# Zero-padded rotary rows in latent attention, and token rows kept in plain column order for the experts

### What is the reference?

```python
def moe_ffn(h, router_w, router_bias, w_gu, w_down, sh_gu, sh_down):
    s = jax.nn.sigmoid(h @ router_w)
    # 8 of 64 experts are picked per token; w are their weights, order sorts the picks by expert
    y = lax.ragged_dot(h[tok], w_gu, sizes)
    g, u = jnp.split(y, 2, axis=-1)
    y = lax.ragged_dot(jax.nn.silu(g) * u, w_down, sizes)
    ...
def mla_mixer(...):
    # q, k: 8 heads, each 128 plain + 64 rotary columns; the rotary key is one for all heads
    s = jnp.einsum('bqhd,bkhd->bhqk', q, k)
    p = jax.nn.softmax(s, axis=-1)
    return jnp.einsum('bhqk,bkhd->bqhd', p, v)
...
for i in range(2):          # layer 0: retention, layer 1: latent attention (mla_mixer)
    x = x + g * mixer(modulate(rmsnorm(x, norm_mix[i]), shift, scale))
    f_in = modulate(rmsnorm(x, norm_ffn[i]), shift, scale)
    x = x + g * moe_ffn(f_in)
```

### What does the change do?

`norm_modulate` now adds the shift in place and in plain column order, so the copy of the scaled row (`scaled_x`), the write that permuted its columns, and one wait of VectorE go. The rows in DRAM are then in plain order too. The permutation moves to TensorE: each of the eight transposes reads as its stationary operand 128 columns that lie four elements (16 bytes) apart, where it read 128 adjacent ones; so both in `norm_modulate` for the experts and in every block of the expert loop. In `attention` the turned rotary queries and keys get 128 partitions in place of 64; two memsets of VectorE clear the upper 64 partitions, TensorE waits for them once, and the rotary matmul runs over 128 rows.

```diff
--- before.py
+++ after.py
@@ -222,6 +222,13 @@
 
 
 
+HK = KD // 2
+
+
+def by_rows(x):
+    return x.rearrange("q (s p k) -> q s k p", s=2, p=P)
+
+
 def norm_modulate(k, ident, layer, which, norm_w, mod_dram, tiles, x_sb, hT, hT_lo=None, x_dram=None, h_dram=None, prefetch=(), by_row=False):
 
 
@@ -242,7 +249,6 @@
         root = k.sb(ctx, "root", [P, T])
         rinv = k.sb(ctx, "rinv", [P, T])
         h = k.sb(ctx, "h", [P, 2, D])
-        scaled_x = k.sb(ctx, "scaled_x", [P, D]) if by_row else None
         turned = k.ps(ctx, "turned", [P, 2, D])
         x_in, scale_in, shift_in = [k.sem("ctx_in"), k.sem("x_in")], k.sem("scale_in"), k.sem("shift_in")
         squares, ms_ready, root_ready, rinv_ready = k.sem("squares"), k.sem("ms_ready"), k.sem("root_ready"), k.sem("rinv_ready")
@@ -312,18 +318,12 @@
                     dve.wait_ge(h_turned, i - 1)
                     if h_dram is not None:
                         dve.wait_ge(h_out[i % 2], 16 * (i // 2))
-                plain = scaled_x[:] if by_row else h[:, i % 2]
+                plain = h[:, i % 2]
                 dve.scalar_tensor_tensor(plain, x_sb[:, t], rinv[:, t:t + 1], scale[:, s], ALU.mult, ALU.mult).then_inc(scaled, 1)
                 dve.wait_ge(scaled, i + 1)
                 if i == 0:
                     dve.wait_ge(shift_in, 16 * len(streams))
-                if by_row:
-                    dve.tensor_tensor(h[:, i % 2].rearrange("q (s k p) -> q s p k", s=2, p=P), plain.rearrange("q (s p k) -> q s p k", s=2, p=P),
-                                      shift[:, s].rearrange("q (s p k) -> q s p k", s=2, p=P), ALU.add).then_inc(h_ready, 1)
-                else:
-                    dve.tensor_tensor(plain, plain, shift[:, s], ALU.add).then_inc(h_ready, 1)
-                if by_row:
-                    dve.wait_ge(h_ready, i + 1)
+                dve.tensor_tensor(plain, plain, shift[:, s], ALU.add).then_inc(h_ready, 1)
                 if hT_lo is not None and i:
                     split(i - 1)
             if hT_lo is not None:
@@ -336,7 +336,8 @@
                 if i >= 2:
                     pe.wait_ge(hT_ready if hT_lo is None else lo_ready, i - 1)
                 for kk in range(KD):
-                    mm = pe.transpose(turned[:, i % 2, kk * P:(kk + 1) * P], h[:, i % 2, kk * P:(kk + 1) * P], ident[:])
+                    cols = by_rows(h[:, i % 2])[:, kk // HK, kk % HK] if by_row else h[:, i % 2, kk * P:(kk + 1) * P]
+                    mm = pe.transpose(turned[:, i % 2, kk * P:(kk + 1) * P], cols, ident[:])
                 mm.then_inc(h_turned, 1)
 
 
@@ -1372,7 +1373,7 @@
                 if not first:
                     pe.wait_ge(xT_ready, 2 * i + j)
                 for kk in range(KD):
-                    mm = pe.transpose(turn_ps[:, kk * P:(kk + 1) * P], rows[:, j, kk * P:(kk + 1) * P], ident[:])
+                    mm = pe.transpose(turn_ps[:, kk * P:(kk + 1) * P], by_rows(rows[:, j])[:, kk // HK, kk % HK], ident[:])
                 mm.then_inc(turned, 1)
 
             def gate_up(i, j):
@@ -2013,7 +2014,7 @@
         qn, qr = k.sb(ctx, "qn", [P, 2, TL, NOPE]), k.sb(ctx, "qr", [P, 2, TL, ROPE])
         qx, qt = k.sb(ctx, "qx", [P, TL, ROPE]), k.sb(ctx, "qt", [P, TL, ROPE])
         kn, vh = k.sb(ctx, "kn", [P, 2, T, NOPE]), k.sb(ctx, "vh", [P, 2, T, MV])
-        qnT, qrT = k.sb(ctx, "qnT", [P, 2, SEQ]), k.sb(ctx, "qrT", [ROPE, 2, SEQ])
+        qnT, qrT = k.sb(ctx, "qnT", [P, 2, SEQ]), k.sb(ctx, "qrT", [P, 2, SEQ])
         knT = k.sb(ctx, "knT", [P, 2, NK])
         top, ntop = k.sb(ctx, "top", [P, 2]), k.sb(ctx, "ntop", [P, 2])
         total, inv = k.sb(ctx, "total", [P, 2]), k.sb(ctx, "inv", [P, 2])
@@ -2025,7 +2026,7 @@
         out_ps = bank[:, 6]
         head_ps = bank[:, 7]
         rows_in = k.sem("rows_in")
-        passed = k.sem("passed")
+        passed, padded = k.sem("passed"), k.sem("padded")
         step, staged, head_turned, head_out = k.sem("step"), k.sem("staged"), k.sem("head_turned"), k.sem("head_out")
         values_staged, first_staged, first_step = k.sem("values_staged"), k.sem("first_staged"), k.sem("first_step")
         scored, top_ready, exp_ready, probs_ready, probs_turned, probsT_ready = (
@@ -2135,7 +2136,7 @@
                 pe.wait_ge(exp_ready, units(h, t) - 2)
                 for lo, hi in ((0, NC), (NC, NK)):
                     pe.matmul(score_ps[t % 2][:, lo:hi], qnT[:, j, t * P:(t + 1) * P], knT[:, j, lo:hi], start=True, stop=False)
-                    mm = pe.matmul(score_ps[t % 2][:, lo:hi], qrT[:, j, t * P:(t + 1) * P], krT[0:ROPE, lo:hi], start=False, stop=True)
+                    mm = pe.matmul(score_ps[t % 2][:, lo:hi], qrT[:, j, t * P:(t + 1) * P], krT[:, lo:hi], start=False, stop=True)
                 mm.then_inc(scored, 1)
 
             def turn_probs(i, j, t):
@@ -2177,6 +2178,7 @@
 
             for r in range(R):
                 turn_head(0, 0, r, first=True)
+            pe.wait_ge(padded, 2)
             scores(0, 0, 0)
             last = MH // 2 - 1
             with pe.Fori(0, last) as i:
@@ -2203,7 +2205,7 @@
                 elif r == 2:
                     act.activation(knT[:, j, NC:NK], head_ps[:, 0:NK - NC], ACT.Copy).then_inc(head_out, 1)
                 else:
-                    act.activation(qrT[:, j], head_ps[0:ROPE], ACT.Copy, scale=float(QK) ** -0.5).then_inc(head_out, 1)
+                    act.activation(qrT[0:ROPE, j], head_ps[0:ROPE], ACT.Copy, scale=float(QK) ** -0.5).then_inc(head_out, 1)
 
             def exps(i, j, t):
                 h = 2 * i + j
@@ -2281,6 +2283,8 @@
                 ins.then_inc(first_step, 1)
                 dve.wait_ge(first_step, made[0])
 
+            dve.memset(krT[ROPE:P], 0.0).then_inc(padded, 1)
+            dve.memset(qrT[ROPE:P], 0.0).then_inc(padded, 1)
             dve.wait_ge(rows_in, 80)
             stage(dve, then, 0, 0)
             dve.sem_inc(first_staged, 1)
@@ -2294,7 +2298,7 @@
     with ExitStack() as ctx:
         oT = k.sb(ctx, "oT", [P, MH, SEQ])
         with ExitStack() as heads:
-            krT = k.sb(heads, "krT", [ROPE, T * P])
+            krT = k.sb(heads, "krT", [P, T * P])
             rq, rk = k.sb(heads, "rq", [P, TL, MH, 2]), k.sb(heads, "rk", [P, T, MH])
             qaT = k.sb(heads, "qaT", [P, QR // P, SEQ])
             kvaT = k.sb(heads, "kvaT", [P, KVR // P, T * P])
```

### What does the profiler show before the change?

One profiled execution on the slowest core, in us unless ns is written; L12 is line 12 of the kernel. 1 busy time (PEld: TensorE's weight loads), 2 busy tenths in 40 slices (PEclk: granted clock), 3 DMA queues, 4 the chain that ended last, 5 costly groups with the idle time before them and its releaser, 6 DMA issues. The chain is left out here.

```text
span 3427.1 us, 43820 instructions
## 1 busy us (share of the span) xinstructions
PE 2993.3 (87%) x14952; PEld 2290.1 (67%) x14952; DVE 2187.0 (64%) x2532; ACT 1639.2 (48%) x1917; POOL 889.6 (26%) x737
## 2 busy tenths in 40 slices
PE   6999999989978869999999956868878799999991
PEld 2986969869656548777777744324455587777771
DVE  3553644536332669888988867332236798888896
ACT  2222222222121238877878746123322688778881
POOL 0000000000000013566555530023200335666650
PEclk7999999999989789999999988879987899999996
DMA  5441522414051339999999966100023699999995
GB/s 180 133 124 53 152 80 89 129 47 143 25 203 59 116 143 377 388 368 381 390 383 382 387 255 242 52 5 0 0 72 148 252 388 354 366 375 371 353 349 234
DMA packets 200085, 732.49 MB, mean 214 GB/s; under 512 B 34700, under 2 KB 81078, under 8 KB 140838
## 3 DMA queue, kind: packets, MB, share of 16 engines
q1 hardware_dynamic: 142712, 633.64, 50.1%
q0 software_dynamic: 44016, 88.98, 6.8%
q10 hardware_dynamic: 13248, 8.39, 0.8%
HBM read 708.77 MB, written 89.21 MB: 233 GB/s over the span
## 5 line engine op out<-in xcount | busy, mean ns | idle before, releaser
L1488 DVE TENSOR_TENSOR gu_lo<-raw_gu,gu_hi 128x2048 fp32r<-128x2048 f32 x288 | 659.7, 2292 | 120.9 <-ACT gu_hi L1430 119.0
L1430 ACT ACTIVATE gu_hi<-raw_gu 128x2048 fp32r<-128x2048 f32 x288 | 551.6, 1917 | 236.9 <-DMA raw_gu<-in_exp_w_gu 214.9
L80 PE MATMUL bank<-gu_hi,xT_hi 128*128 128x512 f32 x1152 | 469.7, 408 | 6.6 <-DVE gu_lo L1488 6.5
L80 PE MATMUL bank<-w_hi,hT_hi 128*128 128x256 f32 x1536 | 444.5, 289 | 17.1 <-issue 9.8
L81 PE MATMUL bank<-gu_lo,xT_hi 128*128 128x512 f32 x1152 | 456.5, 396 | 0.0
L82 PE MATMUL bank<-gu_hi,xT_lo 128*128 128x512 f32 x1152 | 456.3, 396 | 0.0
L82 PE MATMUL bank<-w_hi,hT_lo 128*128 128x256 f32 x1536 | 438.3, 285 | 0.0
L81 PE MATMUL bank<-w_lo,hT_hi 128*128 128x256 f32 x1536 | 435.8, 284 | 0.0
L1331 POOL DMA_INDIRECT rows<-h,from_row x144 | 334.3, 2322 | 122.8 <-POOL from_row L1328 121.9
L1492 DVE TENSOR_TENSOR down_lo<-raw_down,down_hi 128x2048 fp32r<-128x2048 f32 x144 | 330.2, 2293 | 37.0 <-ACT down_hi L1434 24.2
L1343 POOL DMA_INDIRECT y<-y,to_row x144 | 192.1, 1334 | 553.7 <-ACT y L1454 530.1
(11 more groups left out here) (331 smaller groups left out, 4840.2 us busy)
## 6 DMA issues: line engine op xcount, KB each, us to landing
raw_gu<-in_exp_w_gu SPq DMA_DIRECT2D x288, 1024.0 KB, 15.4
raw_down<-in_exp_w_down SPq DMA_DIRECT2D x144, 1024.0 KB, 15.0
ada<-in_ada_w SPq DMA_DIRECT2D x80, 512.0 KB, 3.7
picked<-y SPq DMA_DIRECT2D x20, 2048.0 KB, 14.2
w<-in_ret_w_in SPq DMA_DIRECT2D x32, 1024.0 KB, 5.9
ada<-in_ada_w SPq DMA_DIRECT2D x4, 2048.0 KB, 18.1
raw_wo<-in_ret_w_o SPq DMA_DIRECT2D x8, 1024.0 KB, 5.0
oT<-oT ACTq DMA_DIRECT2D x24, 256.0 KB, 2.6
```

The lines of the kernel that those rows point to most:

```text
L80: pe.matmul(out, hi, w_hi, start=first, stop=False)
L1430: act.activation(gu_hi[:, j, s * HK:(s + 1) * HK], raw_gu[:, j, s], ACT.Copy).then_inc(gu_hi_ready[s], 1)
L1488: dve.tensor_tensor(gu_lo[:, j, at], raw_gu[:, j, s], gu_hi[:, j, at].bitcast(F32), ALU.subtract).then_inc(gu_ready[s], 1)
```

### What were the times without the change?

| | us |
|---|---|
| median of three runs | 3421.33 |
| the profiled execution's own time | 3428.8 |
| its span in the profile | 3427.1 |
| TensorE busy | 2993.3 (87%) |
| TensorE weight load busy | 2290.1 (67%) |
| VectorE busy | 2187.0 (64%) |
| ScalarE busy | 1639.2 (48%) |
| GpSimd busy | 889.6 (26%) |
| mean granted TensorE clock | 0.931 of 2.4 GHz |
| DMA moved | 732.49 MB, 214 GB/s over the span |

### Did it help?

Change in run time: -1.3%.

The changed kernel took 3380.03 us, the median of four runs (3374.42 to 3380.47); the kernel before, timed beside it, 3426.01 us (3412.57 to 3430.79). The ratio is 0.9871, with a 95% interval of 0.9852 to 0.9890: 44 us less, 38 to 51 by the interval. The profiled execution of the changed kernel has a span of 3378.0 us.

A forecast was written before the change was run, and what follows sets the result against it. VectorE was taken to pace the expert norms, TensorE and the DMA engines to be near their limit in the expert loops, and the clock to be what could change in attention. 3421 - 6.5 - 6 = 3409 us, between 3385 and 3445.

The forecast's parts named there:

- that of attention: Attention: of at most 29 us lost to the clock, a quarter to a third returns, 6 us in the likeliest case.
- What can change is the clock: Attention: zero rows do not lengthen matmuls; filling the half-filled score matmuls may raise the granted clock, at most 29 us.
- A quarter to a third of 29 us of clock: Attention: share of the clock loss estimated to return, with better than even odds; 6 us in the likeliest case.
- The norms, 6.5 us: Norm ahead of each expert layer: plain-order add saves some 0.65 us for each of ten tiles, about 6.5 us.
- The expert loops, nothing: Expert loops: strided read taken as free or hidden in TensorE's wait for the product, so no change in time.
- the stated wait: Expert loops: TensorE waited 8.7 us for the product in 33 blocks, 0.26 us a block, which would hide strided reads.
- the 70 ns that the prediction had feared: Expert loops: added time of each transpose if loading every fourth column halves the weight-load rate.
- The feared 43 us: Expert loops: slower transposes add 0.56 us to each of 144 blocks, 0.26 hidden; about 3452 us; slower by over 0.5%: 0.21.

### Why was the prediction wrong?

It gave 3409 us, between 3385 and 3445, and called a time within 0.5% the likeliest; the kernel took 3380 us, 1.3% less than before. The error is one term, that of attention, and what it lacked is the cost of changing between matmuls of 64 and of 128 rows.

**What the change brought, and the main cause.** The main cause is that TensorE no longer changes between matmuls of 64 and of 128 rows, 0.68 us in each score tile. Padding the rotary operands alone took the kernel from 3420 to 3382 us, and attention from 234.6 to 200.6 us. Two things add up to these 34 us. The larger is this change of height, which came four times for each score tile (128 queries of a head against all keys). Each kept a weight load from being brought in behind the running matmul and cost 0.15 to 0.17 us inside the tile, so a tile took 3.26 us at the full clock and now takes 2.58: 0.68 us in each of 32 tiles, 21.8 us. The unpadded kernel with its score matmuls only regrouped, so that two changes a tile are left, had a tile time of 2.87 us and took 14.5 us less in attention, with the same number of 64-row matmuls. A kernel in the old order, with one of its two rotary matmuls padded, has two changes too and the same 2.87 us. The smaller: the mean granted clock of attention rose from 0.88 to 0.96. TensorE's busy time there fell by 37.5 us (206.0 to 168.5); without the 21.8 us of the changes of height 15.7 us are left for the clock. The traces agree: the stretches at the low level held 48.0 us of TensorE's busy time before and 17.0 us after, at half speed a loss of 24.0 and 8.5 us. Some 4 us came back as waiting (TensorE idle 28.6 us before and 32.6 after), most of it for ScalarE's copies of the turned probabilities (15.0 and 18.1 us).

The Trainium skill bears on the first: TensorEngine Tiling (Array Packing), section Key Properties, says that changing the tiling mode drains TensorE. If a change between 64 and 128 rows is a change of mode, this trace agrees, with 0.15 to 0.17 us for each. The Trainium skill's page TensorE: Matmul & The Clock Gate, section Step-by-step: what each phase is for, lets a weight load go ahead of running matmuls where row groups don't conflict or it goes to the background buffer; the loads of this trace went ahead among matmuls of 128 rows and did not between 128 and 64.

**"What can change is the clock": the step that failed.** That zero rows do not lengthen a matmul that streams the same columns was right. But from it the prediction went on to the clock alone, and so left out that the padded matmul could be cheaper. The evidence was in the trace of the kernel before: two matmuls of 512 columns, one over 128 rows and one over 64, started 0.95 us and 1.06 us ahead of the next, where the product with the values, six matmuls of 512 columns in a row over 128 rows, took 5.25 us to the start of the next instruction (2331.98 to 2337.23), 0.88 us a matmul. The durations of these two (1.02 and 1.12 us) show less of it than the distance of the starts. This term was missing, and it measured 21.8 us.

**A quarter to a third of 29 us of clock, to return by the filled rows: too small, and the mechanism isn't shown for rows of zeros.** The prediction took 6 us with better than even odds. It read 2260 to 2450 us of the trace, where the heads ran from 2270.3 to 2504.9; the loss there is 28 us (0.12 x 234.6), so this slip cost little. After the change 8 us were left (0.04 x 201.1), so more than two thirds came back. That the rows filled with zeros did it isn't shown. For filled rows speaks a kernel that filled fewer: with all score matmuls over 64 rows the clock of attention was 0.78 and attention took 241.3 us, where the same order with half of that work over 128 rows had 0.91 and 220.1 us. Against it, for zeros, speaks the kernel that padded two thirds of the rotary columns and kept two changes a tile: behind the low stretch with which attention begins it had a clock of 0.93, just as the kernel without padding whose score matmuls were regrouped to two changes. And regrouping alone, with no row more filled, raised the clock from 0.88 to 0.91. So part of the return came with the denser stream of matmuls that is left when the changes go, a mechanism that the prediction didn't have. About 3 us belong to that first low stretch, 9.7 us before and 3.4 us after; it was 9.5 and 3.0 us in those two kernels as well, so it may be chance. How the rest divides stays open.

**The norms, 6.5 us: right.** The add in plain order took 1225 ns in place of 1939, the two norms got 3.9 and 2.4 us shorter, 6.3 us together. With the column order alone the kernel took 0.9987 of the time before (0.9973 to 1.0002), so in the whole time this gain isn't clear of no gain; the norms' stretches of that trace show it (34.2 to 30.4 us and 33.5 to 31.2 us).

**The expert loops, nothing: right to within some 3 us, and the stated wait shows it.** The prediction saw some 0.26 us a block in which TensorE waits for the product, and held a small cost of strided reading to be hidden there. The strided weight load takes 208 ns in place of 140, close to the 70 ns that the prediction had feared, but it runs beside the transposes: eight of them went from 1.04 to 1.12 us, 0.08 us a block, and the waits for the product shrank as much, from 8.7 us in 33 blocks to 5.7 in 32. The loops took 889.2 and 765.5 us with the new column order alone and 887.9 and 765.7 us with padding alone, in the old one. The DMA engines were busy 0.99 and 0.98 of the same loop before and after, so their pace may have hidden the cost too; no run tells the two apart. The feared 43 us rested on each load's 70 ns reaching the stream of matmuls; only 11 ns of it did. The Trainium skill, SBUF — State Buffer, section Door 1: The DMA port swizzle, says that the memory has lines of 16 bytes and that each access which crosses to a new line pays a penalty; with every fourth float32 each column is a new line, and the load's growth by 68 ns for 128 columns agrees with a penalty. The same paragraph there calls a stride of up to four float32 free; at a stride of four it wasn't here.

The range was too narrow on the fast side because the prediction held only the clock as a mechanism for attention.

### What carries over to other kernels?

Where matmuls of different contraction heights alternate, read the distance between starts on TensorE, and whether the next weight load starts only with its own matmul: each change of height cost 0.15 to 0.17 us here, so pad the short ones with zeros to the full height, or, where that isn't possible, group them by height. Filling only half of the rows in all score matmuls also went with a lower granted clock (0.78 in place of 0.91). A permutation that costs VectorE 0.7 us a tile can be moved into the read of TensorE's stationary operand; here that took 6 us out of the norms, and what it gave in the whole time isn't clear of nothing (0.9973 to 1.0002 of the time before).

### What did the runs show of the hardware?

- A change between 64-row and 128-row matmuls costs 0.15 to 0.17 us at 2.4 GHz inside a tile of four matmuls (2.58 us without a change of height, 2.87 with two, 3.26 with four), and makes the first transpose behind the tile 0.06 us slower (0.33 in place of 0.27 us). A 64-row matmul is otherwise as fast as a 128-row one of the same columns.
- The granted clock of attention was 0.78 with all score work over 64 rows, 0.91 with half of it and two changes of height a tile, 0.88 with half of it and four changes, 0.92 with a sixth of it and two changes (0.93 in both kernels of two changes behind their first low stretch), 0.96 with none and no change. TensorE was busy 89%, 86% and 84% of the stretches with 0.78, 0.91 and 0.96. That rows of zeros raise the clock isn't shown.
- A weight load of 128 float32 columns that lie 16 bytes apart takes 208 ns, of adjacent ones 140 ns; in a run of transposes 11 ns of the 68 show.
